# Key search of a sparse-attention layer: who counts in six of its steps, how the key's low half is added, and when V's last two tiles leave PSUM

**Profile.** How to read it: one execution, slowest core, us unless ns; L and a number is a source line. 1 busy time by engine, 2 the same in 40 slices (tenths; PEclk the granted TensorE clock), 3 DMA queues, 4 the chain that set the end, 5 groups by cost and what they waited for, 6 DMA issues and landing times.

```text
span 190.1 us, 2876 instructions; the slowest of 8 cores (188.0 to 190.1 us)
## 1 busy us (share of the span) xinstructions
PE 180.5 (95%) x972; PEld 151.1 (80%) x972; DVE 138.0 (73%) x333; ACT 126.5 (67%) x225; POOL 119.1 (63%) x71
## 2 busy tenths in 40 slices
PE   6999999997999999999999999997999999999990
PEld 6888888886668888888888888997678886889970
DVE  0536550867889848978799999999779977977444
ACT  3556686685768558566275668594579997968460
POOL 1120500294745488384691999990999999999910
PEclk9999999999999999999999999999999999999999
DMA  5999999999300486896602599964657665378002
GB/s 158 235 265 291 336 330 303 295 355 301 113 2 0 174 295 190 228 309 97 233 2 45 94 368 328 291 205 141 210 203 225 222 191 160 124 226 295 0 0 110
DMA packets 13870, 37.78 MB, mean 199 GB/s; under 512 B 2192, under 2 KB 4624, under 8 KB 13856
## 3 DMA queue, kind: packets, MB, share of 16 engines
q1 hardware_dynamic: 13712, 37.34, 65.0%
q10 hardware_dynamic: 144, 0.26, 0.4%
HBM read 34.39 MB, written 0.52 MB: 184 GB/s over the span
## 4 chain that ended last, share of the span: by engine, by line
PE 44%; DVE 21%; ACT 12%; POOL 12%; issue 5%; DMA 3%; DVEq 1%; ACTq 0%; POOLq 0%
PE banks L624 9%; PE banks L626 8%; PE banks L625 8%; POOL wlo L538 8%; ACT junk_high L1069 5%; ACT junk_low L1069 3%; DVE VP L1194 3%; DMA wraw<-units 3%; DVE ge L1306 3%; POOL cv L606 3%; PE banks L918 3%; DVE cand L1308 3%; DVE mC L1319 2%; PE banks L637 2%; PE banks L903 2%
## 5 line engine op out<-in xcount | busy, mean ns | idle before, releaser
L538 POOL TENSOR_TENSOR wlo<-wraw,whi 128x1024 fp32r<-128x1024 f32 x25 | 59.6, 2407 | 24.3 <-ACT whi L961 18.7
L961 ACT ACTIVATE whi<-wraw 128x1024 fp32r<-128x1024 f32 x25 | 25.9, 1053 | 6.1 <-DMA wraw<-units 6.1
L624 PE MATMUL banks<-whi,xh 128*128 128x512 f32 x72 | 28.2, 392 | 0.0
L626 PE MATMUL banks<-whi,xl 128*128 128x512 f32 x72 | 28.0, 389 | 0.0
L625 PE MATMUL banks<-wlo,xh 128*128 128x512 f32 x72 | 28.0, 389 | 0.0
L624 PE MATMUL banks<-xh,whi 128*128 128x512 f32 x52 | 20.5, 395 | 0.0
L626 PE MATMUL banks<-xh,wlo 128*128 128x512 f32 x52 | 20.3, 390 | 0.0
L625 PE MATMUL banks<-xl,whi 128*128 128x512 f32 x52 | 20.3, 390 | 0.0
L1069 ACT ACTIVATE junk_low<-key,cand 128x512 bf16<-128x512 f32 x16 | 11.6, 724 | 10.8 <-DVE cand L1308 7.4
L1069 ACT ACTIVATE junk_high<-key,cand 128x512 bf16<-128x512 int16 x16 | 11.5, 721 | 8.6 <-DVE cand L1308 7.5
L626 PEld LDWEIGHTS banks<-whi,xl 128*128 128x128 f32 x72 | 13.5, 188 | 2.8
(11 more groups left out here) (236 smaller groups left out, 470.7 us busy)
## 6 DMA issues: line engine op xcount, KB each, us to landing
wraw<-units SPq DMA_DIRECT2D x29, 512.0 KB, 5.2
rows<-x_rows SPq DMA_DIRECT2D x8, 512.0 KB, 16.2
xraw<-xT SPq DMA_DIRECT2D x6, 512.0 KB, 13.7
more_raw<-units SPq DMA_DIRECT2D x5, 512.0 KB, 4.4
whi_raw<-units SPq DMA_DIRECT2D x4, 512.0 KB, 7.0
iqraw<-w_iq SPq DMA_DIRECT2D x2, 520.0 KB, 19.6
adm<-admit SPq DMA_DIRECT2D x2, 512.0 KB, 5.1
xg<-own_T SPq DMA_DIRECT2D x1, 520.0 KB, 6.5
```

Source lines behind the costliest of these rows:

```text
L538: g.tensor_tensor(unit_lo(n), unit_raw(n), unit_hi(n).bitcast(F32), ALU.subtract).then_inc(S["w_lo"], 1)
L624: mm(acc, lh, rh, start=first, stop=False)
L626: return mm(acc, ll, rh, start=False, stop=last)
L961: A(unit_hi(n), unit_raw(n), ACT.Copy).then_inc(S["v_w_hi"] if n in V_UNITS else S["w_hi"], 1)
```

**Old kernel.**

| | us |
|---|---|
| median of 3 runs | 194.15 (193.91 to 197.09) |
| profiled execution, slowest core (core 2) | 190.1 |
| all cores in the profile | 188.0 to 190.1 |
| PE busy, share of the span | 180.5, 95% |
| DVE busy | 138.0, 73% |
| ACT busy | 126.5, 67% |
| POOL busy | 119.1, 63% |
| search, high bits | 62.6 to 91.06 |
| rebuilding of the key | 91.06 to 95.77 |
| search, low bits | 95.77 to 123.52 |
| one step without other work in it | 1.42 |
| mask written | 132.18 to 133.40 |

**Computes.**

```python
SEQ, D_MODEL, N_HEADS, HEAD_DIM, CHUNK, INDEX_TOPK = 1024, 1024, 8, 64, 64, 256

xn = rms_norm(x, norm_pre_g)
proj = einsum("bsd,dp->bsp", xn, w_in)
h, b_gate, c_gate, z_conv, q, k, v, z_attn, q_idx, k_idx, w_idx = split(proj)
y_conv = b_gate * conv3_causal(c_gate * h, conv_w) * silu(z_conv)
# q, k, q_idx, k_idx: partial rotary
score = sum_h(w_idx * relu(q_idx . k_idx))      # 4 index heads, scaled
score = where(pos_k < limit(q), score, -inf)    # chunk-causal
_, sel = lax.top_k(score, 256)                  # per query
o = softmax(q . k[sel] / 8) . v[sel]            # 8 heads of 64
y = concat(y_conv, o * silu(z_attn)) @ w_out
x = x + rms_norm(y, norm_post_g)
```

**Modification.** In search steps 1, 7, 20, 22, 27 and 30 ScalarE counts all 1,024 columns, while VectorE does its scaling or draining work and doesn't count. ScalarE copies the low 16 bits of the key, scaled by 2^-16, into PSUM banks 3 and 4 in steps 13 and 14; at step 16 VectorE makes the new key in one operation from the high half, the threshold and these banks. The work in between the steps gets lists of its own for each of the two engines. V's tiles 6 and 7 are drained by ScalarE after it has made `over`, and by VectorE after `bias`; before, both did so in step 31.

```diff
@@ -58,6 +58,8 @@
 
 OVER = 4.0 * SEQ
 
+LOW = 2.0 ** -BITS
+
 WARM_UP = 9
 
 
@@ -116,13 +118,13 @@
 
 
 
-ACT_STEPS = steps("""h21 h22 h23 h24 e0 e1 h25 t0 e2 h26 ta e3 t1 h27 g0 g1 o0 h28 h29 h30 t2 o1 e4 g2 h31 tc e5 t3 g3 o2 h32 t4 h33 h34 o3 e6 g4 g5
+ACT_STEPS = steps("""v6 v7 h21 h22 h23 h24 e0 e1 h25 t0 e2 h26 ta e3 t1 h27 g0 g1 o0 h28 h29 h30 t2 o1 e4 g2 h31 tc e5 t3 g3 o2 h32 t4 h33 h34 o3 e6 g4 g5
 e7 t5 h35 o4 h36 g6 t6 h37 o5 g7 h38 t7 h39 o6 o7""")
 
 
 
 
-DVE_STEPS = steps("""u m0 m1 m2 p0 m3 r0 r1 ga w26 p1 o0 w27 r2 m4 p2 r3 o1 y1 m5 gz p3 r4 o2 r5 p4 m6 m7 o3 y3 gb yq p5 r6 o4 p6 r7 o5 y5 p7 o6 o7 y7""")
+DVE_STEPS = steps("""v6 v7 u m0 m1 m2 p0 m3 r0 r1 ga w26 p1 o0 w27 r2 m4 p2 r3 o1 y1 m5 gz p3 r4 o2 r5 p4 m6 m7 o3 y3 gb yq p5 r6 o4 p6 r7 o5 y5 p7 o6 o7 y7""")
 
 DVE_UNITS = (OWN_UNITS[ZC_BLOCK][2], OWN_UNITS[ZC_BLOCK][3])
 POOL_UNITS = tuple(n for n in range(20, 40) if n not in DVE_UNITS)
@@ -131,14 +133,16 @@
 
 
 
-TASKS = {2: ["H7"], 3: ["H8"], 4: ["R4", "R5"], 5: ["H9"], 6: ["H10"], 7: ["R6", "R7"], 9: ["P", "H11"], 12: ["B"], 18: ["Q", "V0"], 19: ["V1"], 20: ["V2"], 22: ["V3"],
-         25: ["V4"], 28: ["V5"], 29: ["H20"], 31: ["V6", "V7"]}
+ACT_TASKS = {3: ["H7"], 5: ["H8"], 6: ["H9"], 8: ["H10"], 10: ["P"], 11: ["H11"], 12: ["B"], 13: ["L0"], 14: ["L1"], 18: ["Q"], 19: ["V0"], 20: ["V1"], 21: ["V2"], 22: ["V3"],
+             26: ["V4"], 29: ["V5"], 30: ["H20"]}
+DVE_TASKS = {1: ["R4", "R5"], 7: ["R6", "R7"], 20: ["Q", "V0"], 22: ["V1", "V2"], 27: ["V3", "V4"], 30: ["V5"]}
 
 V_BANK = (2, 5, 6, 0, 1, 3, 4, 7)
 IDX_BANKS = (2, 5, 6)
 K_BANK = (3, 5, 0, 3)
 KI_BANK = (2, 7)
 CONV_BANK = {H_BLOCK: 0, C_BLOCK: 4}
+SPLIT_BANKS = slice(3, 5)
 
 OUT_PARTS = ((0, slice(0, HALF)), (1, slice(HALF, HALF + 2 * P)), (5, slice(HALF + 2 * P, DM)))
 LOGITS = [(h, n) for h in range(IH) for n in range(2)]
@@ -196,7 +200,7 @@
         QTh, _, _ = place("QTh", [P, PAIRS, P], F32R)
         QTl, _, _ = place("QTl", [P, PAIRS, P], F32R)
         key, o_key, _ = place("key", [P, SEQ], F32)
-        kd, o_kd, _ = place("kd", [P, SEQ], F32)
+        kc, o_kd, _ = place("kc", [P, SEQ], F32)
         junk_high, _, _ = place("junk_high", [P, SEQ], BF16, o_kd)
         first_a, _, e = place("first_a", [P, W_A.stop], F32, o_key)
         first_b, _, e = place("first_b", [P, W_B.stop], F32, e)
@@ -239,7 +243,6 @@
 
         kk, o_kk, e = place("kk", [P, SEQ], F32, e)
         assert e <= o_V + (TILES - 1) * 2 * 4 * DC
-        kc, _, _ = place("kc", [P, SEQ], F32, o_kd)
 
         kiH, _, e = place("kiH", [P, SEQ], F32R, o_V)
         adm, _, e = place("adm", [P, SEQ], F32, e)
@@ -284,7 +287,7 @@
             wi_first ki_swapped stored consts_ready ident_ready x_hi x_lo wi_hi wi_lo iqw_hi iqw_lo
             w_hi w_lo zc_lo v_w_hi xg_ready row_squares first_hi first_lo std_ready rstd_ready
             rbc_psum rbc_ready ki_psum ki_tmp ki_sum ki_rope ki_hi ki_lo iq_psum iq_ready wI_ready iq_rope qiT_psum qi_hi qi_lo
-            logit_psum relu_ready key_step cand_ready below_ready search_step kd_ready over_step over_ready sel_step bias_ready
+            logit_psum relu_ready key_step cand_ready below_ready search_step low_ready over_step over_ready sel_step bias_ready
             ki_rest early_hi early_lo k2_hi k2_lo k_half k_psum k_raw k_gathered k_rope k_hi k_lo own_unit own_psum q_ready q_rope qT_psum qT_hi qT_lo v_psum v_unit v_hi v_lo
             r2_built r2_psum r2_ready h_ready u_ready conv_step tz_ready gated y_conv s_psum s_masked p_ready t_psum
             t_hi t_lo p_inv ga_scaled o_psum o_other o_step o_summed y_attn gzT_psum yc_hi yc_lo ya_hi ya_lo out_unit out_psum out_sq out_step out_std out_scaled out_ready""".split()
@@ -338,6 +341,13 @@
         def out_psum(part):
             b, cols = OUT_PARTS[part]
             return pb[b][:, 0:cols.stop - cols.start]
+
+        def counted_alone(step):
+            return step in DVE_TASKS
+
+        def steps_done(step):
+
+            return sum(2 if counted_alone(n) else 3 for n in range(step))
 
         def junk_of(step):
 
@@ -508,7 +518,7 @@
                 load_unit(13)
                 for b in range(PAIRS):
                     scatter_k(b)
-                sp.wait_ge(S["search_step"], 2)
+                sp.wait_ge(S["search_step"], 1)
                 sp.dma_start(adm2[:], t_in["admit"]).then_inc(S["adm2_loaded"], 16)
                 for kind, *at in SP_STEPS:
                     if kind == "w":
@@ -816,7 +826,9 @@
                     if b in IDX_BANKS:
                         pe.wait_ge(S["key_step"], 14)
                     elif b < 7:
-                        pe.wait_ge(S["k_raw"], t + 2)
+                        pe.wait_ge(S["k_raw"], min(t + 2, 2 * PAIRS))
+                        if t >= 5:
+                            pe.wait_ge(S["search_step"], 1)
                     else:
                         pe.wait_ge(S["qT_lo"], 1)
                 tile_rows = slice(t * P, (t + 1) * P)
@@ -1055,6 +1067,10 @@
                 if s == "B":
                     act.wait_ge(S["r2_psum"], 1)
                     A(r2b[:], pb[7][:, 0:OWN], ACT.Copy).then_inc(S["r2_ready"], 1)
+                if s[0] == "L":
+                    n = int(s[1:])
+                    act.wait_ge(S["k_raw"], 2 * PAIRS)
+                    A(banks[:, SPLIT_BANKS.start + n, :], key[:, half[n]].bitcast(U16)[:, 0::2], ACT.Copy, scale=LOW).then_inc(S["low_ready"], 1)
                 if s[0] == "Q":
                     act.wait_ge(S["qT_psum"], 1)
                     A(QTh[:].rearrange("p b s -> p (b s)"), pb[7], ACT.Copy).then_inc(S["qT_hi"], 1)
@@ -1063,30 +1079,28 @@
                     act.wait_ge(S["v_psum"], t + 1)
                     A(v_parts(t)[0], v_psum(t), ACT.Copy, scale=rstd[:, t:t + 1]).then_inc(S["v_hi"], 1)
 
-            def count(step, src):
+            def count(step):
 
                 act.wait_ge(S["cand_ready"], step + 1 + (step >= BITS))
-                A(junk_of(step)[:, HALF:SEQ], src, ACT.Sign, scale=-1.0, bias=cand[:], accum_out=below[:]).then_inc(S["below_ready"], 1)
+                cols = slice(0 if counted_alone(step) else HALF, SEQ)
+                src = key[:, cols] if step >= BITS else key[:, cols].bitcast(I16)[:, 1::2]
+                A(junk_of(step)[:, cols], src, ACT.Sign, scale=-1.0, bias=cand[:], accum_out=below[:]).then_inc(S["below_ready"], 1)
 
             act.wait_ge(S["key_step"], 14)
-            for step in range(2 * BITS + 1):
-                for s in TASKS.get(step, ()):
+            for step in range(2 * BITS):
+                for s in ACT_TASKS.get(step, ()):
                     task(s)
                 if step == BITS:
                     act.wait_ge(S["search_step"], 1)
-                    A(kd[:], key[:].bitcast(I16)[:, 1::2], ACT.Identity, bias=need[:], scale=65536.0).then_inc(S["kd_ready"], 1)
-                if step < 2 * BITS:
-                    low = step >= BITS
-                    count(step, key[:, HALF:SEQ] if low else key[:, HALF:SEQ].bitcast(I16)[:, 1::2])
-                if step == 2 * BITS - 1:
-                    act.wait_ge(S["cand_ready"], 2 * BITS + 2)
-                    act.wait_ge(S["below_ready"], 2 * BITS)
-                    act.wait_ge(S["sel_step"], 3 * 2 * BITS)
-                    A(junk_low[:], key[:], ACT.Sign, scale=-1.0, bias=cand[:], accum_out=below[:]).then_inc(S["below_ready"], 1)
-                    A(minus[:], cand[:], ACT.Copy, scale=-OVER).then_inc(S["over_step"], 1)
-                    act.wait_ge(S["over_step"], 1)
-                    act.wait_ge(S["v_psum"], TILES)
-                    A(over[:], key[:], ACT.Identity, bias=minus[:], scale=OVER).then_inc(S["over_ready"], 1)
+                count(step)
+            act.wait_ge(S["cand_ready"], 2 * BITS + 2)
+            act.wait_ge(S["below_ready"], 2 * BITS)
+            act.wait_ge(S["sel_step"], steps_done(2 * BITS))
+            A(junk_low[:], key[:], ACT.Sign, scale=-1.0, bias=cand[:], accum_out=below[:]).then_inc(S["below_ready"], 1)
+            A(minus[:], cand[:], ACT.Copy, scale=-OVER / LOW).then_inc(S["over_step"], 1)
+            act.wait_ge(S["over_step"], 1)
+            act.wait_ge(S["v_psum"], TILES)
+            A(over[:], key[:], ACT.Identity, bias=minus[:], scale=OVER / LOW).then_inc(S["over_ready"], 1)
 
             for kind, *at in ACT_STEPS:
                 a = at[0] if at else None
@@ -1278,39 +1292,39 @@
 
             SM = S["search_step"]
             V.memset(cand[:], -0.5).then_inc(S["cand_ready"], 1)
-            for step in range(2 * BITS + 1):
-                for s in TASKS.get(step, ()):
+            for step in range(2 * BITS):
+                if step == BITS:
+
+                    dve.wait_ge(S["cand_ready"], BITS + 1)
+                    dve.wait_ge(S["below_ready"], BITS)
+                    dve.wait_ge(S["low_ready"], 2)
```

(70 more changed lines are left out.)

**Forecast.** TensorE was taken to bound the kernel around the change. 194.15 us plus 3.3 for a new gap, less 1.0 and 0.5 for closed gaps, gave 195.95; the forecast was 195.9 us, range 194.6 to 197.4.

**Outcome.** New time over old: 1.032, so slower.

The changed kernel takes 201.19 us (median of 4 runs, 198.90 to 203.10), the kernel before 194.03 us (192.81 to 197.09) beside it: a ratio of 1.032, interval 1.026 to 1.038, so slower by 3%. The forecast was 195.9 us with a range to 197.4, and a chance of 0.80 for a change within 2%; the sign came out as forecast, the size didn't. Ratios leave out executions in which the granted clock was lower on some cores or one core came in late: this one rests on the changed kernel's runs of 198.90 and 200.23 us, not on 203.10 and 202.16, the traced one, in which one core was 4.4 and 3.2 us behind the next.

The account below looks back on a forecast made before the run.

Parts of the forecast that it names:

- the length of the gap: On TensorE ahead of the C block: a new gap of 3.3 us, waiting for V's tiles 6 and 7.
- the C block behind it: The convolution block after the new gap: the sum held no term for it running longer; everything behind was dense TensorE work.
- two credits: On TensorE: 1.0 us for the old gap ahead of the first scores, at most 0.5 us for split weights.
- The C block's start: On TensorE: moves from 124.04 to about 127.4, after hT 0.69, mask 1.14 and V's low parts 1.3 us.
- The 1.0 us of credit: Ahead of the first scores on TensorE: the old gap of 1.01 us closes, because hT is long done.
- The other 0.5 us: TensorE's wait for split weights from GpSimd: at most 0.5 us returned, as GpSimd is released from its 5.5 us mask wait.
- The search was put 7 us shorter: The search beside TensorE: ends some 7 us earlier, at 116.5, through key, V's tiles and six steps.
- The rebuilding of the key: In the search: one operation of some 1.3 us replaces the rebuilding from 91.06 to 95.77, saving 3.3 us.
- TensorE sets the end: From V's tiles to the end: TensorE instructions run almost without a gap, only 1.01 and 0.5 us.
- the mask can't pass H's scaling: On VectorE: H's result is scaled before the mask is written, and the H block ends on TensorE at 124.1.
- a faster search is worth almost nothing here: The search beside TensorE: a shorter one pays only as far as it closes TensorE's gaps of 1.01 and 0.5 us.

**Why the prediction was right in direction and wrong in size.**

**The main cause was named and is shown.** V's last two tiles left PSUM only after the mask, and the C block of the convolution, which overwrites their banks, waited for that: TensorE stood still for 3.9 to 8.8 us, by core. With VectorE draining the two tiles right behind the scan, ahead of the mask, and nothing else changed, the gap is gone on 13 of 16 traced cores and 0.3 to 1.6 us on the others, and the kernel takes 191.3 to 193.7 us, against 192.0 to 195.1 for the kernel before and 198.9 us for the best run of the changed one. With the late drain as the only change to the kernel before, TensorE stood still for 7.1 to 8.1 us on the four cores whose clock came back to full behind the gap, and their spans grew by 8.7 to 10.6 us.

The forecast was 195.9 us in a range of 194.6 to 197.4, with 0.80 for a change within 2%; measured was slower by 3.2%. What failed are three terms of its sum, each read on one core: the length of the gap, the C block behind it, and two credits.

**The C block's start was put at 127.4; it was 128.4 to 130.7 on seven cores and 134.2 on the eighth.** The sum took the mask at 1.14 us. That was the price on core 2 of the kernel before, the one core that the prediction read, where GpSimd had run out of work at the time; on the others the same instruction took 2.77 us. In the changed kernel it took 1.85 to 3.00 us, and on every core it ended 1.1 us after the GpSimd subtraction that was running when it started (core 4: 126.33 and 127.42; core 1: 127.05 and 128.13). The Trainium skill, SBUF — State Buffer, section "SBUF: two separate sides", says that VectorE and GpSimd exclude each other on a shared pair of ports when VectorE reads two inputs from SBUF and GpSimd's instruction reads SBUF as well; by that rule this instruction (mask and admissible keys) should suffer and the V drains, one of whose inputs is in PSUM, should not, and the trace agrees: the two drains took 1.40 us on all eight cores, on core 4 beside a GpSimd subtraction that ran from 126.29 to 129.63.

**The C block was priced at 7.2 us as before; it took 8.8 to 10.2 us.** This term was missing altogether. After the gap TensorE's granted clock was about half (0.50 to 0.56 in the lowest stretches read, that is 1.2 of 2.4 GHz), and the first two of the block's four parts took 3.84 and 3.07 us on core 0 where they take 1.95. With the gap filled by useless multiplications the clock stayed at 1.00 and the block took 7.24 us again. The Trainium skill, TensorE: Matmul & The Clock Gate, section "What's actually happening", describes these same two rates and that the choice between them follows how busy the engine has been; the trace agrees.

The two misses hang together. With the rounding of one weight unit moved out of the search, the mask took 1.22 and 1.38 us on two cores, because no GpSimd subtraction was running at its start or one was about to end. There the gap was 3.24 and 3.41 us, close to the 3.3 forecast, the clock stayed at 1.00 and the C block took 7.35 us. So the forecast gap with an unchanged C block does occur, but on two cores of eight.

**The 1.0 us of credit for a closed gap ahead of the scores did not exist for the kernel.** On core 2 the gap closed, but only core 2 had it. On core 4 the C block ran straight into the scores, 124.18 to 131.43, and so did it on core 0, whose span was 0.4 us shorter than core 2's. The other 0.5 us, waits for split weights, was core 2's as well; the other cores had 0.3 us or none. A gap seen on one core of eight can't be booked for the time of the slowest.

**The search was put 7 us shorter; its last threshold came 4.9 us earlier on core 4, and on core 5 it came at 120.8.** The steps in which ScalarE counts alone took 1.8 us on core 4, as reckoned. The rebuilding of the key fell by less than the 3.3 us forecast, from 2.8 to 1.4 us on core 4, since the 3.15 us of its old operation were core 2's alone and the other seven had 1.2. What was missed is step 30: ScalarE rounds a weight unit there, and the search reaches it before the transfer has landed. ScalarE's wait was 1.3 to 6.1 us, by core. In the traced execution it decides which core is slowest, and the metric is that core. With the rounding moved behind the drains the search was 7.8 us shorter on core 4, the gap was 3.2 to 4.5 us on all cores and the spans ended at 195.0 us instead of 200.2.

**The sum, on core 4:** a wait of 4.0 us, 1.8 us for the low clock (9.00 against 7.25), 0.6 us because V's tiles were done later (the H block ended at 124.8, not at 124.2) make the 6.4 us by which the scores start later; the span grew by 6.1 us. Forecast were 3.3, 0 and 0, less 1.5 of credits.

**Right were** that TensorE sets the end (from the first scores to the end it takes 56.4 to 56.8 us on core 4, before, after and in the experiments), that the mask can't pass H's scaling, and that a faster search is worth almost nothing here: with the gap removed and the search some 5 us shorter, the time can't be told from that of the kernel before.

**What to carry to other kernels.**

Before work is moved behind something on one engine, look up which engine waits for its result, and when; here two 0.7 us drains were cheap where they stood, and behind the mask they held the engine that bounds the kernel. Price a new gap on TensorE with the stretch of low clock that can follow it, and a term from several cores, since one core's duration may be that of an instruction whose neighbour engine happened to be idle. When a stage gets faster, ask which transfer its last steps now meet too early, and look for it on the slowest core.

**What the runs showed of the hardware.**

- After waits of 3.9 to 8.8 us in the changed kernel TensorE's granted clock fell to half for the next few microseconds (0.68 on average over the 5.3 us that followed on core 4), at a cost of 1.6 to 3.0 us. After waits of 3.24 and 3.41 us, on two cores of the kernel with the later rounding, and of 1.60 us, on one core of the kernel with the early drain, it was not lowered: the block's parts took 2.05 and 1.95 us.
- With the late drain alone in the kernel before, the granted clock was 1.00 up to the gap of 7 to 9.5 us and 0.81 from 145 to 190 us on 12 of 16 traced cores; on the other four it came back to 1.00. What decides between the two is open: executions of the kernel before, none of them traced, had mean clocks of about 0.85 on two to four cores too.
- An fp32 multiplication of 128 by 128 by 128 stands in the trace as two instructions and takes 0.22 us (7.1 us for 32).
- The mask, a VectorE instruction with two inputs in SBUF, took 1.22 us with GpSimd idle and up to 3.00 us beside it: whenever a GpSimd subtraction with two SBUF inputs was running at its start, it ended 1.07 to 1.09 us after that subtraction. Beside GpSimd's rounding of K, which has one input, it took 1.22 us on one core and 1.44 us on another. The scan over 1,024 columns took 2.29 us on core 4 before and 4.13 us after.
